# Attention probabilities of every second head turned by DMA, with repacked bf16 weights

### What does this kernel compute?

```python
def one_chunk(args):
    n, qc = args
    kb = lax.dynamic_slice_in_dim(k_pad, n * CHUNK, BAND, axis=1)
    vb = lax.dynamic_slice_in_dim(v_pad, n * CHUNK, BAND, axis=1)
    scores = jnp.einsum("bqhd,bkhd->bhqk", qc, kb).astype(jnp.float32) + bias[None]
    valid = key_slot >= (LEFT_CHUNKS - n) * CHUNK
    scores = jnp.where(valid[None, None, None, :], scores, NEG_INF)
    p = jax.nn.softmax(scores, axis=-1).astype(vb.dtype)
    return jnp.einsum("bhqk,bkhd->bqhd", p, vb)

def swiglu(h, w_gate_up, w_down):
    g, u = jnp.split(h @ w_gate_up, 2, axis=-1)
    return (jax.nn.silu(g) * u) @ w_down
```

### What was edited?

The transposes of odd steps leave TensorE and VectorE: ScalarE issues a transposing DMA from P to PT, both in SBUF, after its exponential. P is 128 x 640 bf16. Even steps are turned as before. PT gets three buffers in place of two, and the normalized pair one in place of two. The product with V stands ahead of the beside matmuls of its step instead of behind them. The bf16 weight units in DRAM are stored in pieces of 1024 elements with 16 elements between them, and loaded piece by piece. The columns of the second head's scores start at 896 in place of 640 of the three PSUM banks. Some resident weights lie in other slots, and some casts are issued at other points.

```diff
--- before.py
+++ after.py
@@ -26,7 +26,7 @@
 N_TOK = N_TILES * NT
 N_OUT = (N_TILES - 1) * NT
 NX = 5
-LATE_AT = ((2, 13, 16, 19), (2, 7, 12, 17), (2, 7, 12, 17), (2, 7, 12, 17))
+LATE_AT = ((8, 13, 16, 19), (2, 7, 12, 17), (2, 7, 12, 17), (2, 7, 12, 17))
 LATE = 17
 HT1, ACT1 = 5, 6
 BY_VECTOR = (("attn", 1), ("ffn0", 4), ("ffn1", 1), ("ffn1", 2), ("ffn1", 3), ("ffn1", 4))
@@ -170,6 +170,12 @@
             o.append(("S", t, i))
         if i < n:
             o.append(("soft", t, i))
+            if i % 2:
+                o.append(("T", t, i))
+        if 3 <= i < n + 3:
+            o.append(("pv", t, i - 3))
+            if (i - 3) % 8 == 7:
+                o.append(("norm", t, (i - 3) // 8))
         while left and (given < total * (i + 1) / steps or i >= steps - 1):
             item = left[0]
             if item[0] in ("k", "q") and item[2] >= (i + 1) // 8:
@@ -178,12 +184,8 @@
                 break
             o.append(left.pop(0))
             given += cost(item)
-        if 2 <= i < n + 2:
+        if 2 <= i < n + 2 and i % 2 == 0:
             o.append(("T", t, i - 2))
-        if 3 <= i < n + 3:
-            o.append(("pv", t, i - 3))
-            if (i - 3) % 8 == 7:
-                o.append(("norm", t, (i - 3) // 8))
         if i >= 4 and (i - 4) % 8 == 7:
             o.append(("tc", t, (i - 4) // 8))
     return o, left
@@ -304,6 +306,13 @@
     return 2 * (i // 8) + i % 2, i % 8 // 2
 
 
+def before_step(t, i):
+
+    if i >= 3:
+        return t, i - 3
+    return (t - 1, 63 - (63 - i) % 3) if t > 1 else None
+
+
 def last_step(h):
     return 8 * (h // 2) + 6 + h % 2
 
@@ -386,9 +395,9 @@
             elif key[1] is not None:
                 s = min(range(RING), key=lambda x: free[x])
             elif name[0] == "gu":
-                s = name[2]
+                s = name[2] if name[2] < 7 else name[2] + 2
             else:
-                s = 11 + 2 * name[2] + name[3] if name[3] < 2 else 15 + name[2]
+                s = (13, 14, 15, 7, 8, 16)[3 * name[2] + name[3]]
             assert free[s] < self.first[key]
             self.slot[key], self.before[key] = s, held[s]
             free[s], held[s] = self.last[key], key
@@ -439,6 +448,10 @@
 BLOCKS = Blocks()
 
 
+def pieces(ap):
+    return ap.rearrange("p (a b) -> p a b", b=PIECE)
+
+
 class Count:
 
 
@@ -542,7 +555,7 @@
         self.x1 = self.dram("x1", [N_TOK, D])
         self.x2 = self.dram("x2", [N_TOK, D])
         self.x3 = self.dram("x3", [N_TOK, D])
-        self.wbf = self.dram("wbf", [len(STREAM), 128, KC * 512], BF16)
+        self.wbf = self.dram("wbf", [len(STREAM), 128, 4, PIECE + GUARD], BF16)
 
         sb = self.sb
         self.top = 16512
@@ -559,10 +572,10 @@
         self.bias = sb("bias", [128, NBIAS, 640], F32, at=at + 8192)
         at += 8192 + NBIAS * 2560
         self.P = sb("P", [128, 3, 640], BF16, at=at)
-        self.PT = sb("PT", [128, 2, 640], BF16, at=at + 3840)
-        self.z = sb("z", [128, 2, 640], F32, at=at + 3840 + 2560)
-        self.pair = sb("pair", [128, 2, 512], BF16, at=at + 3840 + 2560 + 5120)
-        self.tres0 = sb("tres0", [128, NB, 512], F32, at=at + 3840 + 2560 + 5120 + 2048)
+        self.PT = sb("PT", [128, 3, 5, 128], BF16, at=at + 3840)
+        self.z = sb("z", [128, 2, 640], F32, at=at + 7680)
+        self.pair = sb("pair", [128, 512], BF16, at=at + 12800)
+        self.tres0 = sb("tres0", [128, NB, 512], F32, at=at + 13824)
 
         a0 = self.top
         self.act = sb("act", [128, JC, NT], BF16)
@@ -649,6 +662,7 @@
         self.v_done = c("v_done")
         self.z_done = c("z_done")
         self.PT_done = c("PT_done")
+        self.PT_in = [c("PT_in%d" % i, 16) for i in range(3)]
         self.sum_inv = c("sum_inv")
         self.norm_done = c("norm_done")
 
@@ -671,7 +685,7 @@
 
     def scores(self, t, i):
         bank = self.banks.bank[("S", t, i - i % 2)]
-        return self.ps[:, bank:bank + 3, :].rearrange("p a b -> p (a b)")[:, i % 2 * 640:i % 2 * 640 + 640]
+        return self.ps[:, bank:bank + 3, :].rearrange("p a b -> p (a b)")[:, i % 2 * 896:i % 2 * 896 + 640]
 
     def hT_made(self, st, kc):
         return (self.hT_by_dve if by_vector(st, kc // 2) else self.hT_done), (st, kc)
@@ -865,7 +879,7 @@
                 w.wait_ge(self.kq_done, ("q", t, KC - 1))
             qb = step_of(i0)[1]
             q0 = qb * 128
-            for h2, c0, c1 in ((0, 512, 640), (1, 384, 640), (0, 0, 512), (1, 0, 384)):
+            for h2, c0, c1 in ((0, 512, 640), (1, 128, 640), (0, 0, 512), (1, 0, 128)):
                 fc, r0 = i0 // 8, h2 * 64
                 out = self.scores(t, i0 + h2)
                 if (h2, c0) == (1, 0):
@@ -898,12 +912,15 @@
                 bank_of(("pv", t, i // 8), PV1)
             if i == 0:
                 w.wait_ge(self.v_done, (t, NB - 1, 1))
-            w.wait_ge(self.PT_done, (t, i))
+            if i % 2:
+                w.wait_ge(self.PT_in[i % 3], (t, i))
+            else:
+                w.wait_ge(self.PT_done, (t, i))
             c0 = (2 * qb + h % 2) * 64
             for j in range(5):
                 kb = qb + j
                 rhs = self.V[:, (t - 1) % 2 if kb < NB else t % 2, kb % NB, h * 64:(h + 1) * 64]
-                ins = e.matmul(ps[:, PV1[0], c0:c0 + 64], lhsT=self.PT[:, i % 2, j * 128:(j + 1) * 128], rhs=rhs, start=(j == 0), stop=(j == 4))
+                ins = e.matmul(ps[:, PV1[0], c0:c0 + 64], lhsT=self.PT[:, i % 3, j, :], rhs=rhs, start=(j == 0), stop=(j == 4))
             ins.then_inc(mm.sem, mm.add(item))
 
         def turn_ctx(item):
@@ -911,7 +928,7 @@
             w.wait_ge(self.norm_done, (t, hp))
             bank = bank_of(item, MAIN1)
             for qb in range(NB):
-                ins = e.transpose(out=self.psb(bank)[:, qb * 128:(qb + 1) * 128], in_=self.pair[:, hp % 2, qb * 128:(qb + 1) * 128], identity=self.ident[:])
+                ins = e.transpose(out=self.psb(bank)[:, qb * 128:(qb + 1) * 128], in_=self.pair[:, qb * 128:(qb + 1) * 128], identity=self.ident[:])
             ins.then_inc(mm.sem, mm.add(item))
 
         w.wait_ge(self.consts, "all")
@@ -940,7 +957,7 @@
                 v(item, main)
             elif kind == "S":
                 scores(item)
-            elif kind == "T":
+            elif kind == "T" and item[2] % 2 == 0:
                 turn_p(item)
             elif kind == "pv":
                 values(item)
@@ -1047,11 +1064,22 @@
         def exp(item):
             _, t, i = item
             h, qb = step_of(i)
-            if i >= 3:
-                w.wait_ge(mm, ("T", t, i - 3))
+            before = before_step(t, i)
+            if before and before[1] % 2:
+                w.wait_ge(self.PT_in[i % 3], before)
+            elif before:
+                w.wait_ge(mm, ("T",) + before)
             w.wait_ge(self.z_done, (t, i))
             e.activation(out=self.P[:, i % 3, :], in_=self.z[:, i % 2, :], func=AF.Exp, bias=self.st(96 + i % 3), scale=-1.0,
                          accum_out=self.st(104 + 8 * (h // 2 % 2) + 2 * qb + h % 2)).then_inc(self.exp_done.sem, self.exp_done.add((t, i)))
+
+        def turn_p(item):
+
+            _, t, i = item
+            w.wait_ge(self.exp_done, (t, i))
+            if before_step(t, i):
+                w.wait_ge(mm, ("pv",) + before_step(t, i))
+            e.dma_start_transpose(out=self.PT[:, i % 3, :, :], in_=self.P[:, i % 3, :]).then_inc(self.PT_in[i % 3].sem, self.PT_in[i % 3].add((t, i)))
 
         def ctx(item):
             _, t, hp = item
@@ -1088,6 +1116,8 @@
                 kq(item)
             elif kind == "soft":
                 exp(item)
+            elif kind == "T" and item[2] % 2:
+                turn_p(item)
             elif kind == "tc":
                 ctx(item)
 
@@ -1273,9 +1303,9 @@
         def copy_pT(item):
             _, t, i = item
             w.wait_ge(mm, item)
-            if i >= 2:
-                w.wait_ge(mm, ("pv", t, i - 2))
-            e.tensor_copy(out=self.PT[:, i % 2, :], in_=self.psb(bank[item])[:, 0:640]).then_inc(self.PT_done.sem, self.PT_done.add((t, i)))
+            if before_step(t, i):
+                w.wait_ge(mm, ("pv",) + before_step(t, i))
+            e.tensor_copy(out=self.PT[:, i % 3, :, :].rearrange("p a b -> p (a b)"), in_=self.psb(bank[item])[:, 0:640]).then_inc(self.PT_done.sem, self.PT_done.add((t, i)))
 
         def norm(item):
             _, t, hp = item
@@ -1284,9 +1314,9 @@
             e.reciprocal(out=self.st(c + 16, 8), in_=self.st(c, 8)).then_inc(self.sum_inv.sem, self.sum_inv.add((t, hp)))
             w.wait_ge(self.sum_inv, (t, hp))
             w.wait_ge(mm, ("pv", t, 8 * hp + 7))
-            if hp >= 2:
-                w.wait_ge(mm, ("tc", t, hp - 2))
-            e.tensor_tensor(out=self.pair[:, hp % 2, :].rearrange("p (h d) -> p h d", d=64), in0=ps[:, PV1[0], :].rearrange("p (h d) -> p h d", d=64),
+            if hp:
+                w.wait_ge(mm, ("tc", t, hp - 1))
```

(14 more changed lines are left out.)

### Where does the old version spend its time?

One profiled execution on the slowest core, in us unless ns is written; L12 is line 12 of the kernel. 1 busy time (PEld: TensorE's weight loads), 2 busy tenths in 40 slices (PEclk: granted clock), 3 DMA queues, 4 the chain that ended last, 5 costly groups with the idle time before them and its releaser, 6 DMA issues. The chain is left out here.

```text
span 1941.1 us, 30515 instructions; the slowest of 8 cores (1926.8 to 1941.1 us)
## 1 busy us (share of the span) xinstructions
PE 1855.1 (96%) x12224; PEld 932.3 (48%) x12224; DVE 980.5 (51%) x1908; ACT 798.6 (41%) x1551; POOL 197.1 (10%) x410
## 2 busy tenths in 40 slices
PE   2999999799999999999999999999999999999998
PEld 1554444344444444444555445555455554554443
DVE  0566656332433333322665546755577547775532
ACT  3544555222222222234454444555445535444311
POOL 2011112001111011011010110000200002000100
PEclk8999999899999999999999999999999999999999
DMA  9958989956777879559679898524665347532841
GB/s 178 190 146 178 224 193 197 214 103 129 129 121 152 131 141 218 97 185 203 128 159 150 200 286 216 173 92 166 228 240 176 122 155 257 186 131 103 288 174 60
DMA packets 85493, 330.86 MB, mean 170 GB/s; under 512 B 7652, under 2 KB 7782, under 8 KB 69480
## 3 DMA queue, kind: packets, MB, share of 16 engines
q1 hardware_dynamic: 53720, 235.05, 36.6%
q0 software_dynamic: 31632, 93.85, 32.1%
HBM read 384.98 MB, written 63.44 MB: 231 GB/s over the span
## 5 line engine op out<-in xcount | busy, mean ns | idle before, releaser
L803 PE MATMUL ps<-hT,slot 128*128 128x512 bf16 x4512 | 1020.6, 381 | 6.2 <-DMA slot<-wunits 5.7
L803 PEld LDWEIGHTS ps<-hT,slot 128*128 128x128 bf16 x4512 | 426.3, 98 | 505.1 <-issue 22.0
L836 PE MATMUL ps<-slot,act 128*128 128x512 bf16 x1840 | 416.7, 381 | 4.3 <-DVE tres L1240 2.5
L1053 ACT ACTIVATE P<-z,stats 128x640 bf16<-128x640 f32 x256 | 211.9, 828 | 340.9 <-DVE stats L1270 276.4
L836 PEld LDWEIGHTS ps<-slot,act 128*128 128x128 bf16 x1840 | 175.1, 98 | 207.3 <-issue 6.9
L1035 ACT ACTIVATE th<-ps 128x512 f32<-128x512 f32 x198 | 116.7, 590 | 311.1 <-PE ps L803 307.8
L1240 DVE TENSOR_TENSOR tres<-ps,G 128x512 f32<-128x512 f32 x144 | 99.3, 691 | 270.5 <-ACT junk L1025 232.9
L1193 DVE SCALAR_TENSOR_TENSOR th<-th,ps 128x512 f32<-128x512 f32 x198 | 135.7, 685 | 191.6 <-ACT th L1035 191.3
L1270 DVE CUSTOM_DVE_ANT_0 z<-ps,bias 128x640 f32<-128x640 f32 x256 | 209.0, 817 | 33.8 <-PE ps L879 19.3
L1025 ACT ACTIVATE junk<-ps 128x512 bf16<-128x512 f32 x144 | 85.8, 596 | 234.3 <-PE ps L836 232.0
L1278 DVE COPY PT<-ps 128x640 bf16<-128x640 bf16 x256 | 124.5, 486 | 114.1 <-PE ps L891 113.8
(11 more groups left out here) (83 smaller groups left out, 1139.8 us busy)
## 6 DMA issues: line engine op xcount, KB each, us to landing
slot<-wbf SPq DMA_DIRECT2D x96, 1024.0 KB, 7.4
x<-x SPq DMA_DIRECT2D x139, 512.0 KB, 6.1
slot<-wunits POOLq DMA_DIRECT2D x28, 1024.0 KB, 19.1
wbf<-wlater POOLq DMA_DIRECT2D x23, 1024.0 KB, 15.9
bias<-bias_t SPq DMA_DIRECT2D x64, 320.0 KB, 4.7
slot<-wlater POOLq DMA_DIRECT2D x16, 1024.0 KB, 18.3
x<-xa SPq DMA_DIRECT2D x28, 512.0 KB, 12.0
x<-wunits POOLq DMA_DIRECT2D x24, 512.0 KB, 7.7
```

The lines of the kernel that those rows point to most:

```text
L803: ins = e.matmul(ps[:, bank, :], lhsT=W[:, kc, c0:c0 + 128], rhs=hT[:, kc, :], start=(kc == 0), stop=(kc == KC - 1))
L836: ins = e.matmul(ps[:, bank, :], lhsT=lhsT, rhs=W[:, j - j0, :], start=(j == 0), stop=(j == last - 1))
L1053: e.activation(out=self.P[:, i % 3, :], in_=self.z[:, i % 2, :], func=AF.Exp, bias=self.st(96 + i % 3), scale=-1.0, accum_out=self.st(104 ...
```

### How long did it take before?

| what | before |
|---|---|
| time, median of 3 runs (range) | 1949.52 us (1939.12 to 2030.97) |
| the profiled execution, its time | 1942.92 us |
| its span, slowest core | 1941.1 us |
| PE busy | 1855.1 us (96%) |
| PE weight loads busy | 932.3 us (48%) |
| DVE busy | 980.5 us (51%) |
| ACT busy | 798.6 us (41%) |
| DMA queue of SyncE, share of 16 engines | 36.6% (53720 packets, 235.05 MB) |
| DMA queue of GpSimd, share of 16 engines | 32.1% (31632 packets, 93.85 MB) |
| granted TensorE clock, all cores | 0.988 to 0.992 |

### What was expected?

The prediction took TensorE to bound the kernel: from about 1943 us (the profiled execution), less 57 for removed transposes, plus 18 of waits, gives 1904 us, in 8 cases of 10 between 1878 and 1965.

### What happened to the run time?

Run time went up by 9.8%.

| what | after |
|---|---|
| time, median of 5 runs (range) | 2134.39 us (2127.93 to 2271.99) |
| before, the same comparison | 1939.17 us (1936.26 to 2030.97) |
| ratio, 95% interval | 1.0979 (1.0924 to 1.1034): slower |
| the profiled execution, its span | 2140.72 us, 2138.9 us |
| PE busy | 1863.5 us (87%) |

A forecast was written before the change was run, and what follows sets the result against it.

The forecast's parts named there:

- 18 us for all waits for the DMA: TensorE's waits for late turns, in some weight-loading steps and the first attention tile: 15 to 20 us off the gain.
- the waits for the copies, 9.4 us before: TensorE's waits for VectorE's copies of turned P: with 128 copies of 486 ns gone, some of 9.4 us should go.
- The time to land: A transposing DMA of P's 160 KB lands in 3 to 5 us; larger plain transfers took 4.2 and 5.2 us.
- a slack of 5 us: In one odd step, the exponential ends at 1206.5 and its product with V would stand at 1211.5: about 5 us.
- The gain itself: On TensorE, 640 of the 1280 transposes of P go, at 88 ns each, which removes 57 us.
- TensorE bounds the kernel: TensorE is busy in 96% of the span, so work taken from it in attention comes off nearly in full.
- the first attention tile is the worst for the DMA: Turns overrun in the first attention tile, where casts keep the DMA engines 90% busy; within the 15 to 20 us.
- The smaller weight packets: In the weight loads, smaller packets let a turn in sooner and cost little, as the loads have slack.
- ScalarE had room for the issue: ScalarE issues the 128 added transposing DMAs and has room for a microsecond of issue each.
- The moved score columns: The moved columns of the second head's scores are neutral.
- The other side: Turns wait in DMA queues, each landing in 6 us, 1 us late: 128 us added, about 2014 us; slower by over 2%: 0.21.

### Why was the prediction wrong?

The prediction was 1904 us, faster by 2%; measured were 2134.39 us against 1939.17, slower by 9.8%. The main cause is the DMA that turns the odd steps' P: it lands late beside other transfers (88.3 us in 25 waits) and the long waits lower the granted clock; with these DMAs taken out the kernel took 2009.98 us, 124 us less. The second cause is the new order, which makes TensorE wait for VectorE's copy of the turned P in every even step (126.5 us in 128 waits). Each alone is enough to make the change a loss against the 1941.9 us of the kernel before: 2097.65 us with the order mended and the DMA turns kept, 2009.98 us the other way round; with neither, 1912.57 us. The steps that failed are the prediction's 18 us for all waits for the DMA, and its reading that the waits for the copies, 9.4 us before, would shrink.

**The order of the items: a step that was left out.** The prediction took some of the 9.4 us of waits for the copies off; they grew to 126.5 us. It followed an odd step, whose product with V now has no beside matmuls ahead of it, and took that only as a shorter time for the DMA. It never took an even step through the same edit. Before, the list went turn(i), product(i-1), beside matmuls, turn(i+1), product(i), so a whole block of matmuls, 1.9 us or more, hid the copy. In the changed list the turn of an even step ends a step and its product opens the next. The list of items in the diff shows it without any trace. The kernel before with only the even products moved so took 2062.86 us, 121 us over before; TensorE waited 75.2 us for the copies and 43.0 us for the normalization that stood between on VectorE. With the DMA turns out of the changed kernel it still took 2009.98 us; with the even turns then also ahead of the beside matmuls it took 1912.57. So the order is worth 97 us where no DMA hides it.

**The time to land: the step that cost most, right in its middle, wrong in its tail.** The prediction took 3 to 5 us for a turn to land, against a slack of 5 us (from the end of the exponential to the moment at which the product could start), and 15 to 20 us of waits in all. The turns of the changed kernel:

```profile
L1082 ACTq DMA_TRANSPOSE PT<-P x128: 1201/1202/2578, 912.0 to 1974.8; - x128
...
DMA to landing us min/median/max: 2.6/5.1/20.0
```

The median is 5.1 us, about as forecast, and the slack was larger than the 5 us read from one step: from the issue of a turn until TensorE stood ready for its product there were 7.8 us at the median of the 128 and 4.5 us at the least. Still 25 turns landed after that, the slowest at 20 us. Such a turn stops ScalarE too, since its next exponential needs the buffer that the turn is still reading, as here in the first attention tile:

```profile
1056.67 0.76 POOL L1410 DMA_DIRECT2D slot<-wlater  x1 [20.63 <-PE ps L905]
...
1059.45 1.36 ACTq L1082 DMA_TRANSPOSE PT<-P  x1
...
1061.67 0.65 POOL L1421 DMA_DIRECT2D wbf<-wlater  x1 [4.24 <-PE ps L923]
...
1079.52 0.83 ACT L1073 ACTIVATE P<-z,stats 128x640 bf16<-128x640 f32 x1 [10.41 <-DMA PT<-P]
1079.54 0.45 PE L923 MATMUL ps<-V,PT 128*128 128x64 bf16 x5 [12.13 <-DMA PT<-P]
1079.80 3.25 PE L817 MATMUL ps<-hT,slot 128*128 128x512 bf16 x8
```

The turn of 160 KB was issued at 1059.45. TensorE stood ready for it 8.0 us later, and its product started at 1079.54, 12.13 us after that. Two casts of 1 MB of GpSimd were issued around it.

The prediction used medians of larger plain transfers from 1200 to 1240 us, where the DMA engines were busy for 0.60 of the time. That stretch and the step of which the slack was read lie in the second attention tile (the products of the first run from 932 to 1127 us in the kernel before), not in the first. In the first tile the same transfers landed in 10.1 us (1 MB of weights) and 7.1 us (bias) at the median, which was to be read beforehand. There 45.2 of the changed kernel's 88.3 us of waits fell, with a median landing of 7.6 us. A chain that every second step hangs on pays for the slow ones, not for the median.

That other transfers make the turns late is shown for tiles 2 to 4: with the even turns ahead of the beside matmuls the kernel took 2097.65 us, with 134.3 us of waits for the DMA; the same kernel with only a quarter of each weight load took 2011.13 us, with 67.3 us of such waits, 56.7 of them in the first tile, where GpSimd's casts still ran; in tiles 2 to 4 the waits fell from 74 to 10.6 us. Taking the DMA turns out altogether made it 1912.57. What keeps the turns of the first tile late stays open: no run took the casts away, and the change also issues nine of the casts to DRAM in that tile in place of six. The Trainium skill says in "DMA: Bandwidth & Descriptors", section "Rules for kernel authors", that DMAs issued from SP, ACT and GpSimd all run on the same 16 DMA engines and interleave; the quarter loads agree, since fewer bytes in SyncE's queue (155.36 MB in place of 235.05) made ScalarE's turns wait less.

**Why the two parts do not add.** Where TensorE waits for a copy, the DMA gets time to land: 7.8 us of slack at the median with the changed order, 6.8 us with the mended one. With the changed order the DMA turns cost 124 us (2134 less 2010), with the mended order 185 us (2098 less 1913); the order costs 37 us with them and 97 us without. Mending only the order gave back 37 us, because the waits for the DMA rose from 88.3 to 134.3 us.

**The clock.** The prediction had no term for it. In the first attention tile, around the wait of 12.1 us (columns: window, its length, PE busy, PEld busy, DVE busy, ACT busy, POOL busy, granted clock, DMA share, GB/s):

```profile
1067.00:1079.50 12.50, 0.41 (x3) 0.10 (x3) 1.52 (x3) 0.60 (x1) 0.00 (x0) 0.58 1.01 135
1079.50:1083.00 3.50, 3.46 (x16) 1.51 (x16) 0.00 (x0) 0.92 (x2) 0.00 (x0) 0.56 0.00 0
1083.00:1100.00 17.00, 13.66 (x111) 6.94 (x109) 7.36 (x17) 7.26 (x15) 1.44 (x2) 1.00 0.95 141
```

The eight matmuls behind the wait took 3.25 us in place of 1.89, at a granted clock of 0.56, near the lower of the two levels (1.2 of 2.4 GHz). Over the span, the clock fell to 0.965 on this core with 88.3 us of waits for the DMA, and stayed at 0.989 with the DMA turns out and 116.4 us of waits for copies, none over 2.4 us; it was 0.959 with 134.3 us of waits for the DMA (the even turns ahead of the beside matmuls) and 0.970 with 67.3 us (the quarter loads). So it came with the long waits, not with the many short ones. What it cost is seen against the kernel without the DMA turns: TensorE's busy time was 1831.0 us there and 1863.5 us with them, 32.5 us more, 26.6 of which lie in the 4512 matmuls of the beside items (1017.8 and 1044.4 us).

**The gain itself: a term that was mis-sized.** 640 transposes were taken as 57 us, from their busy time of 88 ns each. But the busy time of a short group overlaps its neighbours: five transposes hold 0.44 us in the records, and the next matmul starts 0.28 us after the first. 128 groups of 0.28 us are 36 us. The kernel with the DMA turns taken out and the mended order had 36.2 us less of busy time (1818.9 against 1855.1) and was 29 us faster than before (1912.57 against 1941.9), in line with the slots.

**What was right.** TensorE bounds the kernel, and the first attention tile is the worst for the DMA. The smaller weight packets do help: with the weights laid out whole again, the changed kernel took 2161.37 us, 27 us more, and the waits for the DMA rose from 88.3 to 107.1 us. That they let the usual turn in sooner is not borne out: the median landing was 4.9 us with the whole units and 5.1 us with the small ones. ScalarE had room for the issue: with a quarter of the loads its 128 issues were still there, and tiles 2 to 4 waited only 10.6 us. The moved score columns were not run alone, but stand in the kernel that took 1912.57 us. The other side was named as turns of 6 us each, all 1 us late, and 2014 us in all; it had the right cause and too small a size: with the DMA turns alone, the order mended, the kernel took 2097.65 us, by 40 late turns of up to 11.5 us and not by 128 of 1 us, and the order's part was not foreseen.

### What carries over to other kernels?

When an item moves in a shared list, write out the sequence for every class of step that the move touches, and look for a producer, its copy and its consumer with nothing between them; here 128 gaps of about 1 us outweighed the whole gain (97 us against 29). A DMA that a step waits for has to be judged by its slowest landings beside the other queues, in the stretch where these are fullest, and each long wait costs the matmuls behind it too. The value of short instructions taken from TensorE was here the distance to the next start (36 us), not their own busy time (57 us).

### What was not expected of the hardware?

- A DMA turn of 128 x 640 bf16 from SBUF to SBUF moved as 672 packets of 244 bytes on average (86016 packets and 20.99 MB for 128 turns), took ScalarE's queue 1.2 us to issue, and landed in 2.6 us at the least, 5.1 us at the median and 20.0 us at the most. In tiles 2 to 4 with quarter loads its median of 3.1 to 3.5 us was that of a plain load of 256 KB there (3.3 to 3.6 us). The Trainium skill says in "Advanced Engine Details and Errata", section "X-Bar Transpose (TRN2)", that transposing DMAs are as fast as plain ones; the medians agree in the time to land, but not in the rate, as the plain load moves 1.6 times the bytes in that time.
- 1 MB of weights in smaller packets (92632 in place of 53720 in SyncE's queue, for the same 235.05 MB) landed in 8.1 us at the median against 6.9 us whole, and the kernel was still the faster for it by 27 us.
